# Modulation vectors of a two-layer diffusion backbone: split products with weights moving, against fp32 products with weights stationary

## What was changed

Each unit of modulation weights is now laid out as 8 blocks of 128 x 128 for one block of 128 outputs. TensorE takes a raw block as fp32 stationary operand and the activated condition (two columns) as moving operand. Layer 0's first 6 triples are multiplied after the norm's sums, 5 more ahead of the input projection, and 5 after the sums of the latents' norms. Layer 1's 16 triples are multiplied inside layer 0's attention, two ahead of a pair's scores and one ahead of its first turn. The constants are issued from ScalarE's queue, and those that are needed later from SyncE's, behind seven modulation triples and the projection's weights. The raw weights of an attention pair become one unit of 1024 columns.

```diff
+MOD_FIRST, MOD_NORM, MOD_LAT = 6, 5, 5
+MOD_HEAD = 16
+MOD_COL = 388
...
+    mod_x = [am(f"mod_x{i}", [P, 3, U]) for i in range(4)]
+    MODS0 = ([(mod_x[i], None, 5) for i in range(4)] + [(raw[2], 2, 1), (mod_e[0], None, 5)]
+             + [((mod_e[1], 3, n // 2 + 1), (raw[2], 2, n // 2 + 2))[n % 2] for n in range(N_MOD - MOD_FIRST)])
...
 def _(sp):
-        load_mods(0)
-        slots_split(AT["ain"].u)
+        for n in range(MOD_FIRST):
+            load_mod0(n)
         load_list("ain", [W[TR_AIN + n] for n in range(2)], 2)
+        load_mod0(MOD_FIRST)
+        for name, tile in LATER:
+            sp.dma_start(all_of(tile), io[name]).then_inc(s_later, 16)
+        for n in range(MOD_FIRST + 1, N_MOD):
+            sp.wait_ge(m_used, [m for m in range(n) if MODS0[m][0] is MODS0[n][0]][-1] + 1)
+            load_mod0(n)
         slots_split(AT["four"].u)
...
+        for i in range(PAIRS0):
+            for n in range(3 * i + 2, min(3 * i + 5, N_MOD)):
+                sp.wait_ge(m_used, N_MOD + n - 1)
+                load_mod1(n)
...
-        slots_split(AT["md1"].u)
-        sp.wait_ge(s_phase, 4 * (PHASES["mlp"] + 1))
-        load_mods(1)
...
 def _(pe):
+        def mod_unit(tile, n, out):
+            for k in range(KC):
+                ins = pe.matmul(out, tile[:, n, k * P:(k + 1) * P], scond[:, k, :], start=k == 0, stop=k == KC - 1)
+            return ins
...
-        mods_pe(0)
-        phase_end(pe, "mods0")
         norm_pe(pe, 0, T, sqb)
-        phase_end(pe, "norm0")
-        linear("ain", 6, xn, T, 0)
+        pe.wait_ge(s_scond, 1)
+        for t in range(MOD_FIRST + MOD_NORM):
+            mods0(t)
+        linear("ain", 6, xn, T, 0, lambda k: pe.wait_ge(nr[7], k + 1))
...
+        for t in range(MOD_FIRST + MOD_NORM, N_MOD):
+            mods0(t)
         phase_end(pe, "lat")
...
                 if j == 0:
+                    pe.wait_ge(A["qx"], i * 2 + 1)
+                    for x in range(2 if nxt else 1):
+                        mods1(i, at, x, 3)
                     pe.wait_ge(A["kx"], i * 2 + 2)
...
+            def turning(j):
+                if j == 0 and nxt:
+                    pe.wait_ge(A["qx"], i * 2 + 2)
+                    mods1(i, at, 2, 5)
...
-        mods_pe(1)
-        phase_end(pe, "mods1")
         norm_pe(pe, NORM_AT["n2"], T, sqb)
...
 def _(act):
-        norm_act(act, 0, res_all, T, sqb, rstd, zb, xfb, cols_all(0), lambda k: xn[0][:, k, :], first_ain)
+        norm_act(act, 0, res_all, T, sqb, rstd, zb, xfb, cols_all(0), lambda k: xn[0][:, k, :], lambda: None,
+                 lambda: act.wait_ge(s_mods, 1), lambda k: linear_hi("ain", k - 1) if 1 <= k <= 3 else None)
...
 def _(dve):
+        def first_ain(k):
+            if k == 1:
+                dve.wait_ge(m_used, MOD_FIRST)
+                mods_part(0, 0, MOD_HEAD, bank(0, 0, 2 * MOD_HEAD))
+                norm_scales(0, 0).then_inc(s_mods, 1)
+            if 2 <= k <= 4:
+                linear_lo("ain", k - 2)
...
         phase_end(dve, "att0")
+        dve.wait_ge(m_used, 2 * N_MOD)
+        for t in range(N_MOD):
+            if t % 3 != 1:
+                a, b = 3 * t, 3 * t + (6 if t % 3 == 0 and t < N_MOD - 1 else 3)
+                mods_part(1, a, b, bank(5 if t % 3 == 2 else 3, MOD_COL + 2 * a, 2 * (b - a)))
+        for n in range(2):
+            link(norm_scales(1, n))
...
-        mods_dve(1)
-        phase_end(dve, "mods1")
```

More of the change, by code:

```diff
@@ L46 @@
 BIG = 1e30
+MOD_FIRST, MOD_NORM, MOD_LAT = 6, 5, 5
+MOD_HEAD = 16
+MOD0_FILLS = (0, 0, 6, 5)
+MOD_COL = 388
 GROUP = 4
@@ L104, in plan @@
 def plan():
-    at, u, f = {}, [0, 0, 0], [0, 0, 0, 0]
-    for name, nu, nf in (("md0", (N_MOD,) * 3, (4, 4, 4, 4)), ("ain", (2, 2, 2), (1, 1, 0, 0)),
+    at, u, f = {}, [0, 0, 0], [0, 0, MOD0_FILLS[2] + N_MOD // 2, MOD0_FILLS[3]]
+    for name, nu, nf in (("ain", (2, 2, 2), (1, 1, 0, 0)),
                          ("four", (2, 2, 2), (1, 1, 0, 0)),
@@ L110, in plan @@
                          ("mlp", (2 * FF_CHUNKS,) * 3, (FF_CHUNKS, FF_CHUNKS, 0, 0)),
-                         ("md1", (N_MOD,) * 3, (4, 4, 4, 4)),
                          ("pr1", (PAIRS1,) * 3, (PAIRS1 // 2, PAIRS1 // 2, 0, 0)),
@@ L164, in _build @@
     scond = place("scond", [P, KC, 2], F32)
-    scond_hl = place("scond_hl", [P, KC, P], F32R)
-    hl_sum = place("hl_sum", [P, 2], F32)
     bmod = place("bmod", [P, 2, 48], F32)
@@ L198, in _build @@
     am = Area(x_start)
-    raw_m = am("raw3", [P, 3, U])
-    mrow = [am(f"mrow{i}", [P, 512]) for i in range(3)]
+    mod_x = [am(f"mod_x{i}", [P, 3, U]) for i in range(4)]
+    TRIPLE = 3 * U * 4
+    mod_e = [place(f"mod_e{i}", [P, 3, U], F32, (nc.sbuf_usable_end - (2 - i) * TRIPLE) // 32 * 32) for i in range(2)]
+    MODS0 = ([(mod_x[i], None, 5) for i in range(4)] + [(raw[2], 2, 1), (mod_e[0], None, 5)]
+             + [((mod_e[1], 3, n // 2 + 1), (raw[2], 2, n // 2 + 2))[n % 2] for n in range(N_MOD - MOD_FIRST)])
     ap_ = Area(att_start)
@@ L335, in _build @@
     share = [em(f"share{i}", [P, 1]) for i in range(2)]
+    assert max(ap_.at, a0t.at) <= nc.sbuf_usable_end // 32 * 32 - TRIPLE
     assert max(fm.at, em.at, asm.at, o0.at, ap_.at, a0t.at) <= nc.sbuf_usable_end, (
@@ L344, in _build @@
     s_chain = sem("s_chain")
-    m_blk = sem("m_blk")
-    m_row = sem("m_row")
-    m_tr = sem("m_tr")
+    s_later = sem("s_later")
+    s_mods = sem("s_mods")
+    m_used = sem("m_used")
+    m_full_x, m_full_1 = sem("m_full_x"), sem("m_full_raw1")
     raw_full = [sem(f"raw_full{i}") for i in range(4)]
@@ L391, in _build @@
     PHASES = {n: k for k, n in enumerate((
-        "mods0", "norm0", "ain", "lat", "four", "att0", "split0", "out0", "mlp", "mods1", "norm1",
+        "ain", "lat", "four", "att0", "split0", "out0", "mlp", "norm1",
         "att1", "split1", "out1", "moe"))}
@@ L421, in all_of @@
         return t[tuple(slice(None) for _ in t.shape)]
[L423 to L426, removed]
+    CONSTS = (("cond", cond), ("ones", ones), ("eps", eps), ("xT", res), ("bmod", bmod), ("ng", ng))
+    LATER = (("ident", ident), ("gcol", gcol), ("ones96", ones96), ("ones64", ones64), ("onesr", onesr),
+             ("half2", half2), ("qtab", qtab), ("ktab", ktab))
     E_CONSTS = (("wr", wr), ("tri", tri), ("iot", iot), ("ids", ids), ("slot_n", slot_n), ("steps4", steps4), ("ltj", ltj), ("itn", itn), ("erow", erow))
@@ L431, in _ @@
     def _(sp):
-        for name, tile in CONSTS:
-            sp.dma_start(all_of(tile), io[name]).then_inc(s_const, 16)
         W = io["stream"]
@@ L446, in load_dyn, with load_mod0, load_mod1, load_pair0 @@
                          ).then_inc(raw_full[s], 16)
[L448 to L456, removed]
+        def load_mod0(n):
+            tile, f, _ = MODS0[n]
+            sp.dma_start(tile[:, :, :], three(W[TR_MOD0 + n])).then_inc(m_full_x if f is None else raw_full[f], 16)
+        def load_mod1(n):
+            full = (m_full_1, raw_full[2])[n % 2]
+            sp.dma_start(raw[1 + n % 2][:, :, :], three(W[TR_MOD1 + n])).then_inc(full, 16)
+        def load_pair0(n):
+            sp.dma_start(raw[0][:, n % 2, :], three(W[TR_PAIR0 + n])[:, 0, :]).then_inc(raw_full[n % 2], 16)
         def load_list(name, rows, slots):
@@ L472, in _, with pair_split @@
         slots_split(AT["pr0"].u)
-        load_list("pr0", [W[TR_PAIR0 + n] for n in range(PAIRS0)], 2)
+        pr0 = AT["pr0"].u
+        def pair_split(n):
+            for r in range(3):
+                sp.wait_ge(lo_ready[r], LO0 + pr0[r] + n + 1)
+        load_pair0(0)
+        load_pair0(1)
+        load_mod1(0)
+        load_mod1(1)
+        pair_split(0)
+        load_pair0(2)
+        for i in range(PAIRS0):
+            for n in range(3 * i + 2, min(3 * i + 5, N_MOD)):
+                sp.wait_ge(m_used, N_MOD + n - 1)
+                load_mod1(n)
+            if i + 3 < PAIRS0:
+                pair_split(i + 1)
+                load_pair0(i + 3)
+        sp.wait_ge(m_used, 2 * N_MOD)
         slots_split(AT["out0"].u)
@@ L552, in norm_pe, with norm_act @@
             ins.then_inc(SUM, 1)
-    def norm_act(act, nb, src, n, sq, rs, z, xf, cols, dst_hi, weights=lambda: None):
+    def norm_act(act, nb, src, n, sq, rs, z, xf, cols, dst_hi, weights=lambda: None, scales=lambda: None,
+                 between=lambda k: None):
         SQ, SUM, STD, RSTD, Z, X, HI, LO = nr
@@ L563, in norm_act @@
         act.activation(rs[:, 0:n], slot(3, 0, n), ACT.Sqrt, bias=eps[:, 0:1], scale=1.0 / D).then_inc(STD, 1)
+        scales()
         for k in range(KC):
+            between(k)
             act.wait_ge(Z, nb * 8 + (k + 1))
@@ L577, in norm_act, with norm_dve @@
                 act.activation(dst_hi(k), xf[k % 2][:, 0:n], ACT.Copy).then_inc(HI, 1)
-    def norm_dve(dve, nb, src, n, rs, z, xf, dst_hi, dst_lo, weights=lambda: None):
+    def norm_dve(dve, nb, src, n, rs, z, xf, dst_hi, dst_lo, weights=lambda: None, between=lambda k: None):
         SQ, SUM, STD, RSTD, Z, X, HI, LO = nr
```

(141 more changed lines are left out.)

## The program it belongs to

```python
sc = jax.nn.silu(c)
scc = jax.nn.silu(c_ctx)[None]
for i in range(DEPTH):
    mx = (sc @ w_mod[i] + b_mod[i]).reshape(B, 6, D)       # w_mod[i]: 1024 x 6144
    mc = (scc @ w_mod[i] + b_mod[i]).reshape(1, 6, D)
    xn = rms_norm(hx, norm_g[i, 0]) * (1 + scx1) + shx1
    cn = rms_norm(hc, norm_g[i, 0]) * (1 + scc1) + shc1
    # layer 0: latent attention heads and a Fourier part from one input projection
    # layer 1: neighbourhood attention
    hx = hx + gx1 * ox
    xn2 = rms_norm(hx, norm_g[i, 1]) * (1 + scx2) + shx2
    # layer 0: dense SwiGLU; layer 1: top-2-of-8 SwiGLU experts
    hx = hx + gx2 * y
```

## Where the time went without the edit

| what | value |
|---|---|
| device time, median of 3 (lowest to highest) | 2774.59 us (2765.77 to 2776.25) |
| profiled execution: time, span | 2773.96 us, 2772.2 us |
| instructions | 34642 |
| TensorE / VectorE / ScalarE / GpSimd busy | 85% / 55% / 48% / 18% of the span |
| TensorE's mean granted clock | 0.914 |
| moved by DMA | 400.21 MB |

### One profiled run, no edit

The page is one execution under the profiler, slowest core; times in us unless marked ns, Lnnn a source line. Parts: engine busy times, 40 slices in busy tenths (PEclk is TensorE's granted clock), DMA queues, the critical chain, the costliest instruction groups (busy, mean ns, idle before and its releaser), DMA issues. The chain is left out here.

```text
span 2772.2 us, 34642 instructions
## 1 busy us (share of the span) xinstructions
PE 2347.5 (85%) x12696; PEld 2059.9 (74%) x12697; DVE 1526.8 (55%) x1985; ACT 1331.8 (48%) x1914; POOL 504.6 (18%) x310
## 2 busy tenths in 40 slices
PE   5586888888899999998868898987878878898886
PEld 4375777777699999997647887887767667776765
DVE  5625555554335434433745555445267768687776
ACT  5624455443334323322654444343366657676665
POOL 0001333330000000000002233221023333343333
PEclk9797889989999999999978889998889999999999
DMA  8311000010233333333700001120088887887885
GB/s 352 119 46 68 24 23 23 5 64 1 90 116 117 135 116 135 124 128 144 287 37 37 37 36 52 56 82 1 4 338 315 320 290 284 311 338 288 316 306 209
DMA packets 43168, 400.21 MB, mean 144 GB/s; under 512 B 6512, under 2 KB 7408, under 8 KB 12912
## 3 DMA queue, kind: packets, MB, share of 16 engines
q1 hardware_dynamic: 39424, 385.21, 36.6%
q0 software_dynamic: 3600, 13.11, 1.9%
HBM read 387.81 MB, written 11.53 MB: 144 GB/s over the span
## 5 line engine op out<-in xcount | busy, mean ns | idle before, releaser
L542 DVE TENSOR_TENSOR w_lo<-raw,w_hi 128x1024 fp32r<-128x1024 f32 (+2 forms) x277 | 324.6, 1188 | 391.1 <-ACT w_hi L537 390.9
L537 ACT ACTIVATE w_hi<-raw 128x1024 fp32r<-128x1024 f32 (+2 forms) x298 | 298.1, 1015 | 393.9 <-PE ps L384 331.2
L1915 DVE TENSOR_TENSOR w_lo<-raw,w_hi 128x1024 fp32r<-128x1024 f32 x239 | 353.1, 1495 | 108.6 <-ACT w_hi L1522 106.9
L829 POOL TENSOR_TENSOR p<-p,rinv 128x768 f32<-128x768 f32 (+2 forms) x136 | 158.5, 1165 | 1311.4 <-DVE rinv L817 1311.4
L1522 ACT ACTIVATE w_hi<-raw 128x1024 fp32r<-128x1024 f32 x302 | 318.9, 1059 | 147.0 <-PE ps L384 133.7
L384 PE MATMUL ps<-xm_hi,w_hi 128*128 128x384 f32 x704 | 239.5, 340 | 10.3 <-DVE xm_lo L592 10.0
L384 PE MATMUL ps<-w_hi,xq_hi 128*128 128x512 f32 (+1 forms) x576 | 228.0, 396 | 16.2 <-issue 13.6
L384 PE MATMUL ps<-xm_lo,w_hi 128*128 128x384 f32 x704 | 236.0, 335 | 0.0
L384 PE MATMUL ps<-xm_hi,w_lo 128*128 128x384 f32 x704 | 235.9, 335 | 0.0
L384 PE MATMUL ps<-w_hi,xq_lo 128*128 128x512 f32 (+1 forms) x576 | 218.5, 379 | 0.0
L384 PE MATMUL ps<-w_lo,xq_hi 128*128 128x512 f32 (+1 forms) x576 | 217.9, 378 | 0.0
(11 more groups left out here) (318 smaller groups left out, 5710.2 us busy)
## 6 DMA issues: line engine op xcount, KB each, us to landing
raw<-stream SPq DMA_DIRECT2D x199, 1536.0 KB, 8.4
raw_e<-stream SPq DMA_DIRECT2D x33, 1536.0 KB, 8.7
biasb<-bias SPq DMA_DIRECT2D x8, 896.0 KB, 4.5
res<-xT SPq DMA_DIRECT2D x1, 3072.0 KB, 12.1
raw<-fourier SPq DMA_DIRECT2D x2, 1536.0 KB, 8.1
rows<-xt SPq DMA_DIRECT2D x1, 2048.0 KB, 7.5
out<-res_t SPq DMA_DIRECT2D x1, 2048.0 KB, 17.8
rows<-zeros SPq DMA_DIRECT2D x1, 512.0 KB, 8.3
```

The lines of the kernel that those rows point to most:

```text
L537: act.activation(whi[r][:, 0:cols], src, ACT.Copy).then_inc(hi_ready[r], 1)
L542: dve.tensor_tensor(wlo[r][:, 0:cols], src, whi[r][:, 0:cols].bitcast(F32), ALU.subtract).then_inc(lo_ready[r], 1)
L829: pool.tensor_tensor(p[j % 2][:, 0:n], p[j % 2][:, 0:n], rinv[:, j % 8:j % 8 + 1].broadcast_to([P, n]), ALU.mult).then_inc(A["p"], 1)
L1915: dve.tensor_tensor(ring_lo[r][:, :], raw_e[s][:, u % 3, :], ring_hi[r][:, :].bitcast(F32), ALU.subtract).then_inc(ring_lo_ready[r], 1)
```

## Measured

Slower: a run takes 2.5% more time than it did.

The changed kernel takes 2833.39 us (median of 5, 2831.12 to 2846.24), the kernel before 2769.49 us in the same comparison (2757.11 to 2776.25). The ratio is 1.0247, with a 95% interval of 1.022 to 1.0275. The forecast was 2652 us.

The account below looks back on a forecast made before the run. The prediction took both modulation stages (169 us) to stand alone on the path, with the products that stay mostly under transfers or idle time. 68 - 5 + 62 = 125 us gained gave 2652 us, range 2620 to 2698.

Parts of the forecast that it names:

- What is removed: 169 us, two stages: Both modulation stages stand alone on the path: the first 82 us (19.5 to 102), the second 87 us (1299 to 1386).
- Eight such products took 1.05 us, 0.13 us each: TensorE's price per new product: 24 products per load of three units cost 3.1 us, a layer 50 us, under its transfers.
- The clock: Layer 0's products priced at 0.13 us each; only layer 1's, inside layer 0's attention, at the low clock's 0.22 us.
- Layer 0: 68 us gained up to the latents: Norm starts at about 22 us, scales come about 12 us late; input projection ends near 128 instead of 196.6 us.
- The last five triples ahead of the Fourier part: 5 us lost: Layer 0's last five loads sit in the gap before the Fourier part, whose weights arrive behind them: 5 us lost.
- Attention: 25 us lost: Layer 1's 16 loads in layer 0's attention: 4 us a pair, 22 in all, plus 3 for late VectorE additions.
- The strongest case against the gain: All 768 products at 0.22 us, none hidden: 169 us, all that was removed; kernel near 2790 us. Slower: 0.03.

## Review

### Why the prediction was wrong

The kernel got 64 us slower (2769 to 2833 us) where 2652 us was forecast. The main cause is the price of the new fp32 products on TensorE. A product, a 128 x 128 fp32 block held stationary against two columns, leaves two matmul records of 0.21 us each, so 768 products take 1536 x 0.21 = 323 us. The forecast had 0.13 us for a product, 100 us in all. The change removes 169 us of stages. (The forecast's 2652 us is 2 us above its own sum, 2774.6 - 125.) With seven in eight of layer 1's products left out and everything else kept, the kernel took 2728.7 us, 105 us less. With 128 moving columns in place of two for the first 264 products, which puts them at the higher clock, it took 2779.8 us, 54 us less.

Point by point:

- **What is removed: 169 us, two stages.** Right. The second stage was put at 87 us, and the stretch from the MLP's end to the gate rows of layer 1 fell by 86.6 us (711.5 to 624.9). The first was put at 82 us, of which 68 were to be left at the latents. With both layers' products cut to an eighth, the first work on the latents starts at 129.3 us in place of 197.7, 68.4 us earlier. That it meets the forecast so closely is partly luck: the constants came 13 us later than assumed, and the scales, for which 12 us of products had been charged, had hardly any to wait for. The 84.5 us between 129.3 and the 213.8 us of the changed kernel are products.
- **"Eight such products took 1.05 us, 0.13 us each."** This row priced the products, and it is the step that failed first. The eight are records, and the program issues four products there (`for n in range(4)`); over the whole kernel it issues 96 of them, and the profile has 192 records. The price at the low clock, fifteen records in 3.34 us, was read as 0.22 us for a product in the same way; the program issues 72 of those, and the profile has 144 records. The count by which an operation stands in a profile has to be laid beside the loop that issues it. At that full clock a product is 0.26 us, 200 us for 768: if none of that is hidden, the gain of 125 us was down to about 25 by this alone (an estimate). The Trainium skill ("FP8 and Floating Point Precision", section "TensorE Precision Notes") says that true fp32 takes four passes through the array; the trace agrees in so far as each product here leaves two weight loads and two matmuls.
- **The clock.** The forecast took the full clock for layer 0 and spoke of the low one for the attention only. The row that priced the product stood in a stretch full of 512-column products, at a granted clock of 1.00. Alone, the small ones lose that clock: granted 1.00 until 48 us, 0.50 from 52 us on, until the projection's wide products, and a record goes from 0.11 to 0.21 us. That is some 120 us over both layers (an estimate: 1536 records at 0.21 in place of 0.13 us). For the first 264 products it was shown by giving them 128 columns, the same pair repeated: clock 1.00, 0.11 us a record, 54 us less, while the last five triples of that layer, still with two columns, ran at 0.50. With 32 columns the clock was 0.50 and the time unchanged (2834.6 us). The Trainium skill ("TensorE: Matmul & The Clock Gate", section "Part 1: The HAM clock gate") ties the clock to how busy the engine has been. By its records TensorE was busy for 48.00 of 48.00 us here and was granted 1.2 GHz all the same, so on this stretch the measurement decides.
- **Layer 0: 68 us gained up to the latents.** It lost 16. The first eleven triples' 528 records took about 110 us in place of 35, and the constants were in at 34.8 us in place of the 22 assumed. 75 and 13 us are the 84 missed, within 4. Beside the triples' transfers the activations took 24.8 us in place of 12.1 and were in at about 27 us; the last to land was the 16 KB of norm gains, issued last on the same queue, after 31.0 us (1.8 before). The norm's sums wait for all the constants, though they don't use the gains, so some 8 of the 13 us hang on that wait. No run took it out.
- **The last five triples ahead of the Fourier part: 5 us lost.** It was 33.1. With both layers' products cut to an eighth it was 5.0 (65.6 to 70.6): the order of the loads costs what was forecast, and the rest is the 240 records of these triples.
- **Attention: 25 us lost.** It was 122.6 in the one profile of the changed kernel, and 112 to 115 in two runs with the same products there. The 768 records are 161 us, so some 38 to 49 of them filled idle time, 6 to 8 us a pair; 4.26 + 2.24 = 6.5 us of idle had been read ahead of a pair's scores and its first turn. The idle time was about right, what was put in it was not. The loads, waits and VectorE's additions are worth 3.8 us at most (396.7 to 400.5 us with an eighth of the products left).
- **The strongest case against the gain**, all products at the low clock and none hidden, was the right mechanism at half its size: 169 us of products and 2790 us, because it used the same count. With two records a product, what came was worse than that case.

More columns for all products, 128 in layer 0 and 60 in layer 1, turned the loss into a small gain: 2745.8 us, ratio 0.992 (0.99 to 0.994) to the kernel before. Layer 1's products still ran mostly at the low clock there.

Left open: the experts' stretch was 762.5 us in the one profile of the kernel before and 744.5 to 752.2 us in the profiles of five kernels with the change that have the same number of work items; no run tells why. Products in fp32r were not tried; the kernel before has one record for each of its 384 fp32r products with the condition.

### What to carry to other kernels

Before a duration is taken from a row, divide its count by the number that the program issues: for fp32 products on TensorE here it was two records each. And take the price of a small product from a stretch of its own kind, since inside wide products it is seen at a clock (0.11 to 0.13 us a record) that a long run of them doesn't keep (0.21 us). Work that moves from VectorE and ScalarE to TensorE, which was 85% busy, is paid in full except for the idle time next to it: 38 to 49 of 161 us in the attention. Giving such products more moving columns than they need can pay: with it the changed kernel took 88 us less. And a wait for all constants lasts until the last of them has landed, however small it is; a step that waits only for what it reads was not tried here.

### What the runs showed of the hardware

- TensorE, busy all the time by its records, was granted 0.50 of its clock for over 100 us, while it ran fp32 products of 2 columns, and of 32. With 128 columns the same sequence was granted 1.00.
- So 64 times the moving columns made the products faster: 0.21 us a record with 2 and with 32 columns at 0.50, 0.11 us with 128 at 1.00.
- With 60 columns both were seen: 96 records in 20.71 us at 0.50 where the clock had fallen just before them, during 24 records of one column, and 48 records in 5.5 to 6.1 us right after the wide score products, at 1.00 for most of them.
- One fp32 product left two weight loads and two matmul records: 1536 for 768 products, 192 for 96.
- A 16 KB transfer issued behind 3 MB on ScalarE's queue, with modulation triples under way from SyncE's, landed after 31.0 us; in the kernel before it took 1.8 us.
